# Interleaving the first three projections, one bank for the rotated rows, and key copies on VectorE in a hybrid decoder layer

## The diff under test

It has four parts. The first projections `k`, `qr` and `q0` of group 0 are issued in an interleaved order as the normed chunks of `h` arrive, in place of `k` with a filler matmul after each chunk and then `qr`; `v` moves behind `q0`. From group 1 on the `swap` result goes to bank 7 instead of the next of banks 0 to 2. `KE` is copied by VectorE from `KT`, of which it is the first 64 columns of each 128, in place of a product on GpSimd; the waits of ScalarE on GpSimd go, and the weight loads no longer stand behind the product in GpSimd's program. The transfer of `XVT` waits until the weight unit `("wout", 2, 6)` has landed.

```diff
-QKV0 = ["k", "qr", "v", "q0", "q1", "q2", "q3"]
+QKV0 = ["k", "qr", "q0", "v", "q1", "q2", "q3"]
+WEAVE0 = [("k", (0, 1, 2)), ("qr", (0, 1)), ("k", (3,)), ("qr", (2, 3)), ("k", (4,)), ("qr", (4,)), ("q0", (0, 1)), ("k", (5,)),
+          ("qr", (5,)), ("q0", (2, 3)), ("k", (6,)), ("qr", (6,)), ("q0", (4,)), ("k", (7,)), ("qr", (7,)), ("q0", (5, 6, 7))]
...
+        if key[0] == "swap":
+            self.bank[key] = 7
+            return self.bank[key]
         self.bank[key] = self.turn
...
+    def weave(xs, g, order):
+        h, met = M.H1[g % 2], set()
+        for x in xs:
+            P.dense((x, g))
+        for x, cs in order:
+            for c in cs:
+                if c not in met:
+                    pe.wait_ge(*T["dve_h"].at(("n1", c, g)))
+                    met.add(c)
+                if c == 0:
+                    weight((x, g))
+                    pe.wait_ge(*PS[P.bank[x, g]].take((x, g)))
+                w = M.W[:, slot_of((x, g)), :]
+                mm = pe.matmul(M.PS[P.bank[x, g]][:, :], lhsT=w[:, c * 128:(c + 1) * 128], rhs=h[:, c, :], start=c == 0, stop=c == 7)
+            if c == 7:
+                mm.then_inc(*T["pe_proj"].tick((x, g)))
...
-    for x in QKV0:
+    weave(("k", "qr", "q0"), 0, WEAVE0)
+    swap("k", 0)
+    for x in QKV0[3:]:
         qkv(x, 0)
-        if x == "qr":
-            swap("k", 0)
         if x == "v":
             swap("qr", 0)
...
-        act.wait_ge(*T["pool_gate"].at(i - 2))
...
-        act.wait_ge(*T["pool_gate"].at(2 * hp + 1))
...
+        dve.wait_ge(*t.at(("kt", i)))
+        dve.wait_ge(*P.ke[j].take(i))
+        dve.tensor_copy(out=M.KE[j][:, 0:4, :], in_=M.KT[j][:, :].rearrange("p (q t) -> p q t", q=4)[:, :, 0:64]).then_inc(*t.tick())
+        P.ke[j].fill(i, t)
...
-        if hi > 0:
-            hg_early(c)
-            hg_early(d)
...
-    hg_early(14)
-    hg_early(15)
...
-    sp.wait_ge(*T["pool_gate"].at(15))
+    sp.wait_ge(*P.w[slot_of(("wout", 2, 6))].full(("wout", 2, 6)))
     sp.dma_start(out=M.XVT[:, :, :].rearrange("p a b -> p (a b)"), in_=M.kvs[:, 2048:4096]).then_inc(*T["in_xv"].tick(0))
```

More of the change, by code:

```diff
@@ L335, in __init__ @@
             "dve_h", "dve_x", "dve_rope", "dve_ang", "dve_mask", "dve_mix", "dve_scan", "dve_state", "dve_copy", "dve_set",
-            "dve_gate", "dve_sq", "pool_state", "pool_gate",
+            "dve_gate", "dve_sq", "pool_state",
         ):
@@ L478, in proj @@
         PS[pb].fill(key, T["pe_proj"])
+    def weave(xs, g, order):
[14 more added lines that the diff above has]
+                mm.then_inc(*T["pe_proj"].tick((x, g)))
+                PS[P.bank[x, g]].fill((x, g), T["pe_proj"])
+                done((x, g))
+        seen.add(("n1", g))
     def proj_tokens(wkey, key, g):
@@ L1525, in hg_gate @@
         dve.tensor_tensor(out=M.KT[j][:, :].rearrange("p (q t) -> p q t", q=4), in0=M.TH[j][:, :].rearrange("p (q t) -> p q t", q=4),
-                          in1=M.EN[j][:, :, 1:129], op=ALU.mult).then_inc(*t.tick())
+                          in1=M.EN[j][:, :, 1:129], op=ALU.mult).then_inc(*t.tick(("kt", i)))
         P.kt[j].fill(("kt", i), t)
@@ L1854, in load @@
         P.w[s].fill(key, T["w%d" % s])
[L1856 to L1863, removed]
     def hg_states(i):
```

## The computation

```
h   = rms_norm(x)                              # 2048 tokens x 1024
q_a, k_a, v_a, q_r, f_r, i_r, g_r = split(h @ w_in)
A   = sliding_window_gqa(rope(q_a), rope(k_a), v_a)   # window 128, sinks
R   = hgrn2_chunkwise(q_r, f_r, i_r)           # 4 heads, chunks of 64, gated state
x   = x + concat(rms_norm(A), rms_norm(R) * silu(g_r)) @ w_out
x   = x + cross_attention(rms_norm(x), rms_norm(mem))  # 4 heads, 256 tokens
x   = x + swiglu(rms_norm(x))
y   = rms_norm(x)
```

## The kernel as it stood

| | before |
|---|---|
| median of runs | 960.84 us |
| the profiled execution's own time | 960.43 us |
| its span on the slowest core | 959.2 us |
| TensorE matmuls busy | 914.5 us (95%) |
| VectorE busy | 497.5 us (52%) |
| ScalarE busy | 417.9 us (44%) |
| GpSimd busy | 142.7 us (15%) |
| matmuls' share of the chain that ended last | 84% |

### One profiled run, no edit

How to read it: one execution, slowest core, us unless ns; L and a number is a source line. 1 busy time by engine, 2 the same in 40 slices (tenths; PEclk the granted TensorE clock), 3 DMA queues, 4 the chain that set the end, 5 groups by cost and what they waited for, 6 DMA issues and landing times.

```text
span 959.2 us, 16861 instructions; the slowest of 8 cores (955.3 to 959.2 us)
## 1 busy us (share of the span) xinstructions
PE 914.5 (95%) x5170; PEld 446.5 (47%) x5170; DVE 497.5 (52%) x904; ACT 417.9 (44%) x733; POOL 142.7 (15%) x261
## 2 busy tenths in 40 slices
PE   5998999999999899999999999999999999999995
PEld 1454665445455444444444444444444444444444
DVE  3487678488476866776872222332222442222377
ACT  3579878878878574554451111001111001111343
POOL 5031232223222431000021000000000100000000
PEclk9989999999999999999999999999999999999998
DMA  9995398463662893200374222222212321000036
GB/s 175 223 192 132 63 148 242 81 91 100 116 106 39 154 144 56 34 1 1 45 110 69 41 45 40 34 39 32 35 32 44 42 38 20 1 1 1 1 130 222
DMA packets 41075, 74.81 MB, mean 78 GB/s; under 512 B 4000, under 2 KB 9888, under 8 KB 40864
## 3 DMA queue, kind: packets, MB, share of 16 engines
q0 software_dynamic: 26064, 47.89, 32.9%
q1 hardware_dynamic: 14928, 25.86, 8.7%
HBM read 109.41 MB, written 9.44 MB: 124 GB/s over the span
## 4 chain that ended last, share of the span: by engine, by line
PE 84%; DVE 5%; DMA 4%; issue 3%; ACT 2%; POOL 1%; SPq 0%; DVEq 0%; ACTq 0%; POOLq 0%
PE PS L958 32%; PE PS L529 15%; PE PS L473 11%; PE PS L838 6%; PE PS L619 5%; PE PS L928 4%; DMA X<-xT 4%; PE PS L488 3%; PE PS L562 1%; DVE X L1832 1%; PE PS L737 1%; DMA W<-wu 1%; PE PS L719 1%; PE PS L580 1%; PE PS L940 1%
## 5 line engine op out<-in xcount | busy, mean ns | idle before, releaser
L958 PE MATMUL PS<-HTF,W 128*128 128x512 bf16 x1408 | 304.9, 380 | 0.7 <-DVE HTF L1376 0.7
L958 PEld LDWEIGHTS PS<-HTF,W 128*128 128x128 bf16 x1408 | 137.5, 98 | 167.4 <-issue 1.4
L1341 ACT ACTIVATE GS<-PS 128x512 f32<-128x512 f32 x88 | 52.5, 597 | 345.2 <-PE PS L958 345.2
L1803 DVE TENSOR_TENSOR HID<-PS,GS 128x512 bf16<-128x512 f32 x88 | 60.9, 692 | 230.3 <-PE PS L958 229.2
L1853 POOL DMA_DIRECT2D W<-wu x174 | 93.9, 574 | 531.7 <-PE PS L958 186.3
L473 PE MATMUL PS<-H,W 128*128 128x512 bf16 x576 | 135.0, 379 | 6.8 <-DVE T L1450 3.1
L529 PE MATMUL PS<-HID,W 128*128 128x512 bf16 x480 | 103.9, 379 | 0.0
L1463 DVE TENSOR_TENSOR X<-PS,X 128x512 f32<-128x512 f32 x96 | 66.0, 690 | 72.3 <-PE PS L529 59.2
L473 PEld LDWEIGHTS PS<-H,W 128*128 128x128 bf16 x576 | 52.9, 98 | 68.6 <-issue 13.8
L529 PEld LDWEIGHTS PS<-HID,W 128*128 128x128 bf16 x480 | 46.9, 98 | 56.7
L619 PE MATMUL PS<-XO,W 128*128 128x512 bf16 x256 | 59.8, 379 | 0.6 <-DVE XO L1729 0.6
(11 more groups left out here) (153 smaller groups left out, 1058.6 us busy)
## 6 DMA issues: line engine op xcount, KB each, us to landing
W<-wu POOLq DMA_DIRECT2D x158, 256.0 KB, 6.7
X<-xT SPq DMA_DIRECT2D x10, 1024.0 KB, 12.0
yT<-X SPq DMA_DIRECT2D x6, 1024.0 KB, 4.2
W<-wu POOLq DMA_DIRECT2D x16, 224.0 KB, 3.7
X<-xT SPq DMA_DIRECT2D x8, 256.0 KB, 7.4
X<-xT POOLq DMA_DIRECT2D x4, 512.0 KB, 22.7
yT<-X SPq DMA_DIRECT2D x8, 256.0 KB, 2.3
T<-pos SPq DMA_DIRECT2D x4, 256.0 KB, 8.5
```

The costliest lines, as they stand in the source:

```text
L958: mm = pe.matmul(M.PS[pb][:, :], lhsT=w[:, c * 128:(c + 1) * 128], rhs=M.HTF[g][:, c, :], start=c == 0, stop=c == 7)
L1341: act.activation(out=M.GS[pair % 2][:, :], in_=M.PS[pa][:, :], func=AF.Silu).then_inc(*T["act_gate"].tick())
L1803: dve.tensor_tensor(out=M.HID[:, jj, g * G:(g + 1) * G], in0=M.PS[pa + 1][:, :], in1=M.GS[pair % 2][:, :], op=ALU.mult).then_inc(*T["dve_m ...
```

## Measured

The kernel now needs 0.51% more time.

The kernel after took 966.3 us (median of the runs) against 960.7 us for the kernel before on the same chip. The ratio is 1.0051 with a 95% interval of 1.0038 to 1.0065: slower by about 5 us, and outside the range that was forecast. The ratio leaves out one run of the kernel after, of 1120.9 us, in which the cores of one die showed a granted clock near 0.83 in place of 0.99. The profiled executions are 966.31 us after and 960.43 us before; the spans of their eight cores run from 957.0 to 965.3 us after and from 955.3 to 959.2 us before.

A forecast was written before the change was run, and what follows sets the result against it. TensorE, busy for 95% of the span, was taken as the bound. Terms of -0.4 + 1 + 1 - 0.9 - 0.9 gave -0.2 us, taken as -0.8 with some of the interleaving's gain: 960.0 us, range 957.4 to 962.4.

The forecast's parts named there:

- The transfer kept off the weights: Behind half 7, at 335.24 us: the weights TensorE awaited for 0.91 us come sooner, 0.9 us gained.
- The swapped rows in bank 7, the bank of the denominators: Halves 3 and 5: denominators wait for bank 7 until VectorE has read the swapped rows, 1 us lost in each.
- the old waits: Halves 1, 3 and 5: TensorE's wait for the cosine product before `qr`, 0.92 us in half 5, goes; half 1 gains 0.9 us.
- The key copy: VectorE's chain ahead of the denominators in half 5: copying the keys on VectorE lengthens it by an estimated 0.2 us.
- The interleaved first projections: Start: 2 us less on TensorE by 26 us, expected back as longer waits for the load of X.
- the masks that run without GpSimd: Start, VectorE's masks behind the load of X: somewhat faster without GpSimd's product beside them, about 0.4 us gained.
- the strongest way to slower: Whole kernel: bank 7 wait costs 1 us in three halves, sixteen key copies 1 us more, no start gain: 963 us.

## Looking back

### Why the prediction was wrong

The main cause of the slowdown is two new waits of TensorE, each worth over 3 us on the mean core. The denominators' matmul waits for a PSUM bank that now holds the swapped rows of the rotary embedding, and the weights of the product with XVT (the values of cross-attention) come late because XVT's transfer, held back, now runs beside them with the load of X that is queued behind it. The mean core lost 3.05 us to the first (1.25 in half 3, 1.80 in half 5) and 3.70 us to the second. It won back 1.01 us between the middles of halves 2 and 3, where the key copy took work off GpSimd, and 1.65 us in half 7, where the key copy and the held transfer did so together.

With the swapped rows back in the old banks the kernel took 1.0019 of the time before, where the whole change took 1.0051. The hold put alone on the kernel before took 1.0055. Taking the hold out does not by itself bring the time back: with the swapped rows in the old banks and no hold at all the kernel took 1.0017, and with the hold replaced by a wait that puts the transfer 1.4 us later than without one, 0.9981.

**The transfer kept off the weights: the step that failed.** The prediction counted 0.9 us gained, since the transfer would no longer meet the weights that TensorE awaited ahead of the last output projection of half 7. The wait at that place did go, but the transfer has to run somewhere. It is issued at 331.27 us in place of 313.84, and the next 1 MB of X, queued behind it on the sync engine, follows at once. The sync engine's issues on core 0, before and after:

```profile
313.84 0.34 SPq L1985 DMA_DIRECT2D XVT<-kvs  x1
318.31 0.38 SPq L1934 DMA_DIRECT2D X<-xT  x1
```

```profile
331.27 0.34 SPq L2001 DMA_DIRECT2D XVT<-kvs  x1
331.70 0.69 SPq L1950 DMA_DIRECT2D X<-xT  x1
```

GpSimd issues the weights of the XVT product at 332.65 and 334.38 us, right behind these 1.5 MB. They took 15.3 and 16.4 us to land, where the same two loads took 12.6 and 12.1 us before. TensorE awaited weights until 351.06 us, 3.19 us on this core. The stage grew on every core, from 14.8 us to between 17.0 and 19.5. So 3.70 us were lost behind half 7, in a stage that the prediction gave no term at all: it looked at what the transfer left and not at what it would meet.

**The swapped rows in bank 7, the bank of the denominators: right in kind, its size too small.** A loss of 1 us was foreseen in each of halves 3 and 5, with 0.9 us gained in half 1. Measured were 1.25, 1.80 and a gain of 0.07. The chain was as foreseen: VectorE reads the rows late, and the denominators wait 1.9 to 2.1 us three times on the slowest core. Two terms were missing. Where the clock fell behind the wait, the stage lost two to three times as much: in half 5 cores 1, 2, 3 and 6 took 36.7 us, core 0, with a granted clock of 0.70 and 0.88 in two stretches of 4 us behind the wait, 37.9, and core 5, with 0.50 and 0.72, 39.1, against 35.6 before. In half 1, where no wait for the bank was counted, one of 2.13 us and the lower clock behind it (0.50 and 0.65 in two stretches of 2 us on core 0) used up what the old waits gave back.

**The key copy: taken for a small cost, in fact a gain.** The prediction gave it 0.2 us of delay per copy, and 0.4 us of gain at the start. The delay is 0.14 us. The gain lay where the prediction did not look: from the middle of half 2 to that of half 3 the six kernels with the key copy took 36.8 to 37.2 us, the two without it 38.0. All six also have the interleaved start, so no run had the key copy alone, but the trace shows what goes. GpSimd's products had slowed VectorE. Half 2 on core 0, VectorE, GpSimd and TensorE before, and then VectorE and TensorE after:

```profile
125.81 2.75 DVE L1376 SCALAR_TENSOR_TENSOR H<-X,PRM,NR 128x512 bf16<-128x512 f32 x2
...
126.66 1.34 POOL L1861 TENSOR_TENSOR KE<-TH,EN 128x256 bf16<-128x256 f32 x2
...
129.41 0.94 PE L737 MATMUL PS<-PT,VA 128*64 128x512 bf16 x4 [1.22 <-DVE AT L1564]
```

```profile
130.62 1.41 DVE L1402 SCALAR_TENSOR_TENSOR H<-X,PRM,NR 128x512 bf16<-128x512 f32 x2
...
132.89 0.94 PE L765 MATMUL PS<-PT,VA 128*64 128x512 bf16 x4
```

The two products of the norm take 2.75 us beside GpSimd and 1.41 us without it, and TensorE's wait of 1.22 us for VectorE is gone. Half 7 of the kernel before on core 0, VectorE, GpSimd and TensorE, and then VectorE after:

```profile
311.39 2.27 DVE L1525 TENSOR_TENSOR KT<-TH,EN 128x512 bf16<-128x512 f32 x1
...
311.75 1.35 POOL L1861 TENSOR_TENSOR KE<-TH,EN 128x256 bf16<-128x256 f32 x2
...
316.42 0.60 PE L580 MATMUL PS<-W 128*128 128x256 bf16 x4 [1.61 <-DVE W L1394]
```

```profile
317.91 0.68 DVE L1551 TENSOR_TENSOR KT<-TH,EN 128x512 bf16<-128x512 f32 x1
```

The same product takes 2.27 us beside GpSimd and 0.68 us without it, and the wait of 1.61 us that hung on VectorE is 0.15 us after. Of the sixteen such products on this core only this one and one at the start (1.20 us) were slowed; the others took 0.68 to 0.69 us. In the Trainium skill, "GPSIMD Engine Reference", section "Specifications", GpSimd's SBUF interfaces are shared with VectorE, with contention for VectorE's instructions that have two SBUF inputs. The trace agrees: this product has two, and its time is 3.3 times as long.

That slowness had a use. XVT's transfer waits for this product, so GpSimd held it back by 1.6 us: it is issued 12.97 us behind the joint sums of half 6 (a matmul that all kernels have) in the kernel before, and 11.37 us behind them with the key copy and no hold. Half 7 then takes 35.8 to 35.9 us where it took 35.0 before, because XVT meets the weights of the output projection: 4.82 us of waiting on one core. Issued 1.4 us later, the transfer left half 7 at 34.30 us and the stage behind it at 15.27. Held as in the whole change, about 12 us later, it left half 7 at 33.39 us but the stage behind it at 18.47, so that the long hold only moves the collision.

**The interleaved first projections: right in the main.** Their gain was expected to come back as waits, since the load of X sets the pace at 46 us, and on the mean core nearly all of it did. But the forecast kept 0.6 us of it, beside 0.4 us for the masks that run without GpSimd, and start to the middle of half 1 took 74.83 us before and 74.71 after, 0.12 us less for both. No run had the interleaving alone; on one chip the three kernels with it took 75.8, 76.0 and 76.9 us to that point and the one without it 76.4.

**The range.** Its upper end, 962.4 us, left no room for two costs at once, and the case written down as the strongest way to slower, 963 us, had the bank and the delay by the copies, and nothing of the transfer. It lay above the range. Its own costs of 3 and 1 us on the time before give 964.8 us; 963 us comes out only with both gains of 0.9 us kept, among them that of half 1, where the same case has the bank cost 1 us.

### What to carry to other kernels

When a transfer is moved out of the way of one load, ask which loads are issued where it lands, and what is queued behind it on the same engine. Hold it by as little as the first collision needs: here a transfer issued 1.4 us later paid, and one issued about 12 us later cost 3.7 us in the stage behind. A bank that frees a rotation is only free if its new reader comes before its old user, so compare the end of the read with the start of the next write in the trace. When work leaves an engine, look for others that were slowed by it, and for transfers whose timing hung on that.

### What the runs showed of the hardware

GpSimd's products made a VectorE product of 0.68 us last 2.27 us (128 partitions by 512 elements), although they touched nothing that it writes. In half 5 of the kernel after, an idle wait of TensorE of 1.7 to 1.9 us was followed by a granted clock of 0.50 to 0.72 over 4 us on four cores and of 1.00 on the other four, in the same execution. So nearly the same wait cost 1.1 us on four cores and 1.9 to 3.5 us on the others.

Transfers issued by the sync engine and by GpSimd slowed one another when they were in flight together. On core 0 XVT took 6.0 us to land before and 11.0 after, the 1 MB of X 11.9 and 19.6, and the later of the two weight loads from GpSimd 12.1 and 16.4. The Trainium skill, "DMA: Bandwidth & Descriptors", section "Issuing engines are not separate DMA queues", says that transfers run on the same 16 DMA engines and interleave whichever engine starts them, and these times agree.
